# Six weights of the second tile in the feed forward's buffer, earlier write-backs, and six down products moved ahead of the second merge

### What does this kernel compute?

```python
u = rmsnorm(h, norm_mix_g)
q, f, i, og, xp, ga, gb = split(u @ w_in)         # units F, Q, OG, V (for i), XP, GA, GB
o = hgrn2_mixer(q, f, i, lb)                      # KA, P, O: chunkwise recurrence
ya = (rmsnorm(o) * sigmoid(og)) @ w_br_hgrn       # BH
yb = pool_mixer(xp, w_pool_grp, scale) @ w_br_pool  # GP, BP
mixed = sigmoid(ga) * ya + sigmoid(gb) * yb       # the "merge": GB, BP, GA, BH for j = 0..7
h = h + mixed @ w_out                             # OP
u = rmsnorm(h, norm_ffn_g)
h = h + (silu(u @ w_ffn_gate) * (u @ w_ffn_up)) @ w_ffn_down   # FG, FU, D
out = rmsnorm(h, final_norm_g)
```

### What does the change do?

The first six units that the second tile uses (F 0, V 0 with four units, Q 0) are loaded into the first 6,144 columns of `ACT`, as soon as the first tile's third BH product is done in the plan, with a semaphore of their own; the first write into `ACT` then waits for the products that read them. The write-backs of the first tile's FG, FU and D units are ordered 10 us after the planned issue of their load, where they were ordered behind the eighth load after it. The first six of the 24 down products of tile 0 stand ahead of the merge of tile 1 and no longer behind it; the next six take their place behind it.

```diff
--- before.py
+++ after.py
@@ -24,8 +24,10 @@
 UW = 1024
 NEXTRA = 7
 NSLOT = 14
+NAHEAD = 6
 NDENSE = 5
 LAG = 8
+LANDING = 10.0
 POOL_FROM = 2
 MARGIN = 0.8
 LOAD_US = 2.3
@@ -244,6 +246,8 @@
     if kind == "u2":
         return "v", 0.69, 7.0, "", [("rN2", t, 0)] + ([("FU", t - 1, NFC - 1)] if t else [])
     if kind == "ac":
+        if (t, i) == (0, 0):
+            return "v", 0.63, 2.5, "", [("sl", 0, 0), ("FU", 0, 0), ("F", 1, 0), ("V", 1, 0), ("Q", 1, 0)]
         return "v", 0.63, 2.5, "", [("sl", t, i), ("FU", t, i)] + (all_of("D", t - 1, 24) if t and i == 0 else back("ac", t, i, 1, NFC))
     if kind == "dd":
         return "v", 0.62, 2.5, "", [("D", t, 3 * i + 2)]
@@ -539,6 +543,8 @@
     p.flush("N2", 0)
     for m in range(1, NT + 1):
         down = [("D", m - 2, i) for i in down_order()] if m >= 2 else []
+        if m == 2:
+            down = down[6:]
         up = [(k, m - 1, fc) for fc in range(NFC) for k in ("FG", "FU")]
         outp = [("OP", m - 1, j) for j in range(8)] if m >= 2 else []
         if m >= 2:
@@ -549,6 +555,8 @@
         for s in down[:6]:
             p.put(*s)
         work = outp + down[6:] + up
+        if m == 1:
+            work += [("D", 0, i) for i in down_order()[:6]]
 
         def fill(k):
             for _ in range(k):
@@ -617,11 +625,14 @@
         NORMS.append((_k, _t, _i // 8))
 
 
+AHEAD = (("F", 1, 0), ("V", 1, 0), ("Q", 1, 0))
+
+
 def unit_slots():
 
 
     order, slot, before, held = [], {}, {}, {}
-    ring, extra = 0, 0
+    ring, extra, ahead = 0, 0, 0
     for kind, t, i in STEPS:
         for k, name in enumerate(units_of(kind, i)):
             key = (kind, t, i, k)
@@ -631,6 +642,9 @@
             elif t == 0 and UIDX[name] < UIDX["WG16"]:
                 s = NSLOT + extra % NEXTRA
                 extra += 1
+            elif (kind, t, i) in AHEAD:
+                s = NSLOT + NEXTRA + ahead
+                ahead += 1
             else:
                 s = ring % NSLOT
                 ring = s + 1
@@ -714,11 +728,14 @@
     for k in range(3):
         at(0.05 + 0.01 * k, "cst", 0, k)
     for n, key in enumerate(FIRST):
-        at(min(ISSUE[n + LAG] if n + LAG < len(FIRST) else 1e9, END[key[:3]] + 0.1) + 0.1, "wb", 0, n)
+        when = ISSUE[n + LAG] if n + LAG < len(FIRST) else 1e9
+        if key[0] in ("FG", "FU", "D"):
+            when = min(when, ISSUE[n] + LANDING)
+        at(min(when, END[key[:3]] + 0.1) + 0.1, "wb", 0, n)
     for n, (key, _) in enumerate(UORDER):
         if key[1]:
             prev = USED_BEFORE[key]
-            at(END[prev[:3]] + 0.3, "load", key[1], n)
+            at(END[prev[:3]] + 0.3 if prev else END["BH", 0, 2] + 0.01 * n, "load", key[1], n)
     at(END[X1_AFTER], "x", 1, 0)
     at(END[X2_AFTER] + 12.0, "x", 2, 0)
     for t in range(NT - 1):
@@ -816,6 +833,7 @@
         st_out = [sem(f"o{i}") for i in range(NH)]
         e_out = [[sem(f"e{i}{j}") for j in range(2)] for i in range(2)]
         w_in = {(c, s): sem(f"{c}{s}") for c in "vwb" for s in range(NSLOT + NEXTRA) if c != "w" or s < NSLOT}
+        ahead_in = sem("ahead")
 
         FA, BA = Arena(fa_t, FSZ), Arena(ba_t, BSZ)
         KA_, P_, O_, PN_, NB_ = 6, 7, 6, 5, 4
@@ -863,6 +881,7 @@
         ONESB = BA.alloc(128)
         RM = {n: (ACT[NFC - 1] if n == NTF and n not in SIZES[1:] else BA.alloc(n)) for n in sorted(set(SIZES))}
         WSLOT = [Buf(wr_t, i * UW, UW) for i in range(NSLOT)] + [Buf(fa_t, HBLK[2].off + i * UW // 2, UW, True) for i in range(NEXTRA)]
+        WSLOT += [Buf(ba_t, ACT[0].off + i * UW, UW) for i in range(NAHEAD)]
         IDENT = HBLK[1].sub(0, CB_TOT)
         NRST = {"N1": RSTD[0], "N2": RSTD[1], "N3": RSTD[2]}
 
@@ -936,6 +955,9 @@
         def tensor_program(e):
             def unit(kind, t, i, k=0):
                 key = (kind, t, i, k)
+                if (kind, t, i) in AHEAD:
+                    e.wait_ge(ahead_in, 16 * NAHEAD)
+                    return WSLOT[SLOT[key]]
                 e.wait_ge(w_in["v" if t == 0 else "w", SLOT[key]], 16 * LOADS[key])
                 return WSLOT[SLOT[key]]
 
@@ -1382,6 +1404,10 @@
                     e.wait_ge(fu_mm, NFC * t + i + 1)
                     if t and i == 0:
                         e.wait_ge(dn_mm, 24 * t)
+                    elif i == 0:
+                        e.wait_ge(f_mm, 8 + 1)
+                        e.wait_ge(v_mm, 14 + 7)
+                        e.wait_ge(q_mm, 8 + 1)
                     e.tensor_tensor(out=ACT[i].ap(lo, n), in0=ps[BANK["FU", t, i]][:, 0:n - lo], in1=SG[i % 2].ap(lo, n), op=ALU.mult).then_inc(ac_ok, 1)
                 elif kind == "dd":
                     a, b = cols("D", t, 3 * i)
@@ -1521,12 +1547,13 @@
                     key, name = UORDER[i]
                     u, slot, prev = UIDX[name], SLOT[key], USED_BEFORE[key]
                     m = WU[u][4] * WU[u][5]
-                    e.wait_ge(*unit_done(*prev))
-                    if prev[1] == 0:
-                        e.wait_ge(w_in["b", slot], 16 * LOADS[prev])
+                    if prev:
+                        e.wait_ge(*unit_done(*prev))
+                        if prev[1] == 0:
+                            e.wait_ge(w_in["b", slot], 16 * LOADS[prev])
                     if t == 1:
                         e.wait_ge(w_in["b", SLOT[landed[name]]], 16 * LOADS[landed[name]])
-                    e.dma_start(out=WSLOT[slot].ap(0, m), in_=wsc[u, :, 0:m]).then_inc(w_in["w", slot], 16)
+                    e.dma_start(out=WSLOT[slot].ap(0, m), in_=wsc[u, :, 0:m]).then_inc(w_in["w", slot] if slot < NSLOT else ahead_in, 16)
                 elif kind == "x":
                     s, n = t % NH, SIZES[t]
                     if t == 1:
```

### What did one profiled run look like?

How to read it: one execution, slowest core, us unless ns; L and a number is a source line. 1 busy time by engine, 2 the same in 40 slices (tenths; PEclk the granted TensorE clock), 3 DMA queues, 4 the chain that set the end, 5 groups by cost and what they waited for, 6 DMA issues and landing times.

```text
span 2177.0 us, 38442 instructions; the slowest of 8 cores (2168.3 to 2177.0 us)
## 1 busy us (share of the span) xinstructions
PE 2074.2 (95%) x11476; PEld 1109.5 (51%) x11476; DVE 1006.8 (46%) x1722; ACT 1059.5 (49%) x1530; POOL 598.9 (28%) x705
## 2 busy tenths in 40 slices
PE   6677998899999999999999999999999999999998
PEld 3333454455555555555555555555555555555557
DVE  4654364336523752366236733573357434742323
ACT  4742574257633773367326832584267425752021
POOL 4111011011233414241424241524142414221500
PEclk9889999999999999999999999999999999999999
DMA  9999888776855575557555666567555755565577
GB/s 197 216 189 218 226 183 189 201 180 180 270 166 169 160 220 163 174 154 221 160 180 154 187 198 178 155 173 213 178 156 156 228 176 158 160 192 174 175 203 216
DMA packets 232789, 405.26 MB, mean 186 GB/s; under 512 B 24208, under 2 KB 66704, under 8 KB 232592
## 3 DMA queue, kind: packets, MB, share of 16 engines
q1 hardware_dynamic: 210080, 364.55, 56.3%
q0 software_dynamic: 20880, 36.32, 11.4%
q10 hardware_dynamic: 1632, 1.94, 0.3%
HBM read 385.94 MB, written 53.08 MB: 202 GB/s over the span
## 4 chain that ended last, share of the span: by engine, by line
PE 85%; DMA 9%; ACT 2%; issue 2%; DVE 1%; SPq 1%; ACTq 0%; DVEq 0%; POOL 0%; POOLq 0%
PE psa L952 75%; DMA wsc<-wr 4%; DMA wr<-wpk 3%; PE psa L971 3%; PE psa L972 3%; PE psa L994 1%; DMA wr<-wsc 1%; SPq L1519 1%; PE psa L1013 1%; PE psa L1003 1%; PE psa L1011 1%; PE psa L1022 1%; DMA fa<-xT 1%; ACT L1128 0%; PE psa L1070 0%
## 5 line engine op out<-in xcount | busy, mean ns | idle before, releaser
L952 PE MATMUL psa<-ba,wr 128*128 128x452 bf16 (+3 forms) x8556 | 1668.7, 352 | 38.5 <-DMA wr<-wsc 18.8
L952 PEld LDWEIGHTS psa<-ba,wr 128*128 128x128 bf16 x8556 | 829.5, 98 | 788.1 <-issue 61.4
L1492 POOL TENSOR_TENSOR fa<-fa 128x452 f32<-128x452 f32 x160 | 160.2, 1002 | 331.4 <-DVE fa L1344 171.3
L1385 DVE TENSOR_TENSOR ba<-psa,fa 128x452 bf16<-128x452 f32 (+1 forms) x198 | 124.4, 630 | 262.2 <-PE psa L952 225.4
L1338 DVE SCALAR_TENSOR_TENSOR fa<-fa,psa 128x452 f32<-128x452 f32 (+1 forms) x144 | 90.5, 628 | 285.3 <-PE psa L952 274.6
L1187 ACT ACTIVATE fa<-psa 128x452 f32<-128x452 f32 (+1 forms) x198 | 108.6, 550 | 231.1 <-PE psa L952 229.5
L1182 ACT ACTIVATE fa<-psa 128x452 f32<-128x452 f32 (+1 forms) x144 | 79.1, 550 | 288.1 <-PE psa L952 288.0
L1316 DVE SCALAR_TENSOR_TENSOR fa<-fa,psa 128x128 f32<-128x128 f32 x288 | 99.5, 346 | 120.1 <-PE psa L1003 98.8
L1277 POOL TENSOR_TENSOR fa<-fa 128x452 bf16<-128x452 f32 x56 | 65.8, 1175 | 320.3 <-DVE fa L1338 320.3
L1242 POOL TENSOR_TENSOR ba<-fa 128x452 bf16<-128x452 f32 x56 | 70.2, 1254 | 245.4 <-ACT fa L1142 177.8
L1288 DVE TENSOR_TENSOR_SCAN fa<-ba,fa 128x452 f32<-128x452 bf16 (+1 forms) x72 | 83.0, 1153 | 89.9 <-ACT fa L1136 89.9
(11 more groups left out here) (94 smaller groups left out, 1897.2 us busy)
## 6 DMA issues: line engine op xcount, KB each, us to landing
wr<-wsc SPq DMA_DIRECT2D x1040, 256.0 KB, 2.9
wr<-wpk POOLq DMA_DIRECT2D x79, 256.0 KB, 20.6
wsc<-wr SPq DMA_DIRECT2D x79, 256.0 KB, 8.8
fa<-xT SPq DMA_DIRECT2D x8, 1808.0 KB, 10.5
wr<-wsc SPq DMA_DIRECT2D x72, 192.0 KB, 2.5
outT<-fa SPq DMA_DIRECT2D x7, 1808.0 KB, 11.3
fa<-wpk POOLq DMA_DIRECT2D x49, 256.0 KB, 10.6
wsc<-fa SPq DMA_DIRECT2D x49, 256.0 KB, 7.7
```

Source lines behind the costliest of these rows:

```text
L952: last = e.matmul(out[:, 0:b - a], lhsT=w.ap(k * 128, (k + 1) * 128), rhs=s.ap(a, b), start=start and k == 0, stop=stop and k == len(src) - 1)
L1385: e.tensor_tensor(out=ACT[i].ap(lo, n), in0=ps[BANK["FU", t, i]][:, 0:n - lo], in1=SG[i % 2].ap(lo, n), op=ALU.mult).then_inc(ac_ok, 1)
L1492: e.tensor_tensor(out=(SQB if p else SQA).ap(0, n - lo), in0=x[kc].ap(lo, n), in1=x[kc].ap(lo, n), op=ALU.mult).then_inc(ps_ok[k], 1)
```

### How fast was the old version?

| | us |
|---|---|
| time, median of 3 runs (lowest, highest) | 2190.37 (2190.01, 2190.49) |
| the profiled execution's own time | 2178.57 |
| its span on the slowest core (core 1) | 2177.0 |
| spans of the eight cores | 2168.3 to 2177.0 |
| TensorE busy | 2074.2 (95%) |
| ScalarE, VectorE, GpSimd busy | 1059.5, 1006.8, 598.9 |

### Faster or slower?

The edit saved 1.2% of the run time.

The changed kernel takes 2163.57 us, median of four runs (the fastest 2162.37), where the kernel before took 2190.19 beside it; the ratio is 0.988 with a 95% interval of 0.9861 to 0.9899, so it is faster by 26.6 us. In some executions, whatever the kernel, the cores of one die run at a lower granted clock (0.88 in one of the four here, 2385.18 us); the ratios and the times given from here on leave such executions out. On another chip the pair was measured again: medians of 2157.22 and 2180.17 us, ratio 0.9888 (0.9869 to 0.9908). The profiled execution after took 2162.37 us, its span on the slowest core (core 7) 2160.8. The forecast was 2171 with a range of 2160 to 2186.

A forecast was written before the change was run, and what follows sets the result against it. The prediction took TensorE to bound the kernel over most of the span; 25.5 us taken off at two gaps, less 6 us given back, made net 19.5 us, thus 2171 us, with a range of 2160 to 2186.

The forecast's parts named there:

- the first gap: After tile 0's second norm, TensorE waits 11.98 us for tile 1's first unit; 12.0 us wait and 2.5 clock come off.
- the second gap: Ahead of and inside tile 1's merge, TensorE waits 5.78 us for pooled input and 6.8 us for loads.
- the sum of 19.5: Whole kernel: 25.5 us taken off at both gaps, 6 us given back, net 19.5 us.
- Waits for weights in the merge: Tile 1's merge: earlier write-backs free slots, taking off 5 of 6.8 us, and 2 us for the clock.
- The wait for the pooled input: At tile 1's merge: six down products, some 10 us of work, fill the gap, taking off 4 of 5.78 us.
- 6 us given back: From 320 to 360 us, DMA at 0.98: the earlier turn and six f32 loads must pass through, costing 6 us.
- The strongest way to the other side: First feed forward: early write-backs hold up tile 1's loads, second gap lengthens, costing 25 us, about 2201 us; slower 0.05.

### Why was the prediction right: two gaps, closed apart, and little given back?

The forecast was 2171 us in a range of 2160 to 2186; measured were 2163.57 against 2190.19, 26.6 us less where 19 were forecast. The main cause is as it was told: TensorE stood still twice for weights that were late because of order and slots. Loading the second tile's first six units ahead closes the first gap, worth 10 us (alone the kernel took 0.9953 of the time before, the stretch around the gap went from 119.3 to 109.7 us on the mean of the cores). The earlier write-backs close the second gap, worth 7 to 10 (alone 0.9948; the stretch around the second merge went from 350.4 to 343.0 us alone, and from 351.9 to 342.0 with the six units in place). Moving the six down products is worth 2 to 4. The direction and the place were right. The terms of the sum were not all so: two were too large, one too small, and 6 us were taken off for a cost that hardly came, so that the sum of 19.5 beside 20 us in the traces owes something to luck.

- **First gap, 12.0 us of wait and 2.5 of clock: too large.** On core 1, from which the numbers were taken, the stretch went from 121.1 to 108.5 us, 12.6; over the eight cores the wait was 7.5 to 12.5 us and the mean gain 10.1. The eight products that took 3.17 us now take 1.69, as said. What was not said: once its weights are there, the V product of the second tile waits 1.7 us for ScalarE to empty its banks, where it waited 0.31. 29 of the 40 cores of the five traces with the six units ahead, on three chips, take 108.5 to 108.7 us, and none takes less.
- **Waits for weights in the merge, 5 of 6.8 us and 2 of clock: right alone, too small in the whole.** The earlier write-backs took 7.4 us off that stretch alone and 9.9 with the first gap closed. With them alone, SyncE's wait on write-backs from 320 to 405 us was 4.4 us where it had been 42.3, and TensorE had no wait for merge weights left, so the 6.8 us count in full. With the first gap closed there was more to win: with the six units ahead and the write-backs in their old order, the slowest core waits 9.4 us for those weights. That the loads are held back by a wait in the issuing queue, and not in the DMA engines, is also how the Trainium skill has it ("DMA: Bandwidth & Descriptors", in the section on the anatomy of one DMA): a wait on a semaphore happens on the issuing sequencer before dispatch, and the DMA engines themselves do not wait. The trace before agrees: between 360 and 400 us SyncE's queue spent 26.9 us in such waits, at a DMA share of 0.52.
- **The wait for the pooled input, 4 of its 5.78 us: too large by the traces.** The down products do fill it: it is gone on every core. But taking them out again lengthens the stretch by only 1.7 us (340.3 to 342.0), by 3.3 where the six units are not ahead (339.7 to 343.0), and not at all where the write-backs are in their old order (353.3 to 351.9). The ratios, 0.9888 with and 0.9907 without them, are 4 us apart with intervals that overlap. What the prediction left out is that the products bring their own f32 weights and write-backs into SyncE's queue ahead of the next weights: in its place stand waits for weights of 5.3 us on the mean of the cores. On core 7, the weight of the product that had waited for the pooled input went out behind a write-back of 5.26 us and behind the third tile's input of 1,808 KB, and took 16.0 us.
- **6 us given back because the DMA engines were at 0.98: this step failed.** With the six units ahead, the stretch around the second merge changes by +1.5, -1.0 and +0.6 us in three pairs of kernels that differ only in these units (and in part in the chip). The window at 0.98 was counted as a toll on all that starts sooner; but the next one, at 0.52 before, could take 1.01 (273 GB/s where there had been 161), and the turn had room once its transfers went out in time. Where something was given back is at the down products, in the point above.
- **The strongest way to the other side did not happen.** It was that early write-backs would wait for their landing at the head of SyncE's queue and hold up the loads behind them. SyncE does wait there (30.8 us in fifteen waits from 320 to 405 us with the early write-backs alone, the longest 6.2), but TensorE has no wait for a weight in that stretch.

Two things lie outside the two stretches. In the first trace after, the second norm of the first tile ends 3.6 us later on the mean of the cores (212.7 against 209.0) because the second tile's input lands late: 8.44 us of wait at 169 us on core 7. This load goes out at 129.9 us there, ahead of the first changed transfer in SyncE's queue (175.0 us), and on another chip the same kernel had the mark at 209.9. So it is no price of the change. It may belong to the chip: all three executions there have a mean span of the cores of 2155.7 to 2157.7 us, against 2150.3 to 2153.4 on the other.

And the timed runs gained 4 to 7 us more than the two stretches. On the later chip this is mostly accounted for: of 23.5 us, 21.1 are the fall of the mean span of the cores, and 2.4 come from the slowest core standing 3.6 us above that mean where it stood 6.0. Why it stands closer was not tested. On the first chip the spans of the kernel before are not on record and its times, 2186.93 to 2190.49 us, lie above those of the two other chips (2178.81 to 2184.16); where its last 3 us come from stays open.

### What carries over to other kernels?

When one in-order queue carries both write-backs and loads, look at what that queue waits for, not at how busy the DMA engines are: here 26.9 of 40 us went into waits for write-backs, the engines stood at 0.52 and TensorE waited for weights, and issuing the same write-backs earlier, with no byte less, gave 7 to 10 us (13 with the down products moved). At a turn between stages, put the first weights of the next one into memory that is idle until after they are read. Do not price a filled wait at its full length: the work that fills it brings its own weights through the same queue, and of 5.8 us that it covered 1.7 came off the stretch and at most some 4 off the time.

### What was not expected of the hardware?

A 128 KB load from `wsc` took 2.2 us in the median of a whole run (core 7 of the first trace after) and 16.0 us right behind the 1,808 KB input of the third tile and a write-back (365.32 to 381.31 us on core 7); core 1 of the same trace had 16.7 us at the same place. Where such loads went out ahead of that input they took 5.6 and 5.7 us. Issuing that write-back took 5.26 us on SyncE's queue, and another one 0.38 us before the change (348.17 us, core 1).

The input of the second tile, the same transfer at the same place in the program, took 32.0 us on core 1 and 38.4 us on core 7 of the same execution. It was also issued 5.1 us later on core 7 (129.90 against 124.84), and the last product of the second norm came 8.5 us later there (217.17 against 208.65 us).
